# Score products that share a bank put last in each pair, and new orders of work on all engines

## The diff under test

In `scores`, the key products of a pair of heads are first collected, split at bank borders, and then issued in two passes: first all that do not lie in the shared bank for the group's third head, then those that do. The bias products follow as before. Before, the third head's product in the shared bank, with the semaphore wait ahead of it, came as the pair's second product. All the written lists of units (PE, ACT, DVE, POOL, SP) are replaced by new ones. The core of the diff:

```diff
+                def pieces(h, a, b):
+                    cuts = [a] + [x for x in range(a + 1, b) if (640 * place_in_scores(h) + x) % 512 == 0] + [b]
+                    return zip(cuts, cuts[1:])
+                def in_shared_bank(h, a):
+                    return h % 4 == 2 and (640 * place_in_scores(h) + a) // 512 == 2
                 def add(p, rows, h, a, b, lhsT, rhs, stop=False):
                     at, e = 640 * place_in_scores(h), h % 2
-                    for lo, hi in zip(cuts, cuts[1:]):
-                        bank = (at + lo) // 512
-                        if bank == 2 and h % 4 == 2 and shares and last_odd:
+                    bank = (at + a) // 512
+                    if in_shared_bank(h, a) and shares and last_odd:
                             last_odd.pop().then_inc(s_odd, 1)
                             PE.wait_ge(s_odd, 1 + SHARED.index((n, g)))
...
                         for c0, width, r in key_pieces(n):
                             for p, lo, hi in CHUNKS:
                                 a, b = max(c0, lo), min(c0 + width, hi)
                                 for e in range(2):
-                                    add(p, 64, 2 * j + e, a, b, Q[rows[e], p:p + 64], ...)
+                                    keys.append((p, 64, e, a, b, KT[rows[e], j, r + a - c0:r + b - c0]))
+                    for both_rows in (False, True):
+                        for p, count, e, a, b, k in keys:
+                            for lo, hi in pieces(2 * j + e, a, b):
+                                if both_rows == in_shared_bank(2 * j + e, lo):
+                                    add(p, count, 2 * j + e, lo, hi, Q[rows[e], p:p + count], k[:, lo - a:hi - a])
```

The repeated part of TensorE's list, for one tile:

```diff
-    Pc_21 Pk_21 Pa_21 S_21 st_20 Pv_21 V_20.1 Pb_21 g_19 Pz_21 p_19 Ph_22 S_21.1 g_19.1 p_19.1 Pq_22 wo_20 V_21 wo_20.1
+    Pc_21 Pk_21 st_20 Pa_21 S_21 Pv_21 V_20.1 Pb_21 Pz_21 g_19 S_21.1 g_19.1 p_19 Ph_22 p_19.1 Pq_22 wo_20 V_21 wo_20.1
```

In ScalarE's list (e are the exponentials, t the gate's tanh):

```diff
-    a_21 e_21 e_21.1 sqa_20 e_21.2 t_19 e_21.3 z_21 h_22 e_21.4 t_19.1 q_22
+    a_21 e_21 e_21.1 sqa_20 e_21.2 e_21.3 z_21 t_19 t_19.1 e_21.4 h_22 e_21.5 q_22
```

More of the change, by code:

```diff
@@ new lines @@
+    Pv_4 S_4.1 st_3 Pz_4 g_2 g_2.1 V_4 p_2 Ph_5 Pk_5 Pq_5 wo_3 p_2.1 S_5 wo_3.1 Pc_5 V_4.1 Pa_5 Pv_5 Ph_6 Pb_5 Pz_5 S_5.1 st_4 Pc_6 g_3 p_3 Pv_6 V_5 Pq_6 Pk_6 g_3.1 p_3.1 S_6 wo_4 Pa_6 wo_4.1
+    V_5.1 Pb_6 st_5 Ph_7 S_6.1 Pz_6 Pq_7 g_4 p_4 Pk_7 V_6 wo_5 wo_5.1 g_4.1 S_7 V_6.1 p_4.1 Pc_7 st_6 Pa_7 Pv_7 Pb_7 g_5 S_7.1 g_5.1 wo_6 p_5 wo_6.1 V_7 Ph_8 Pc_8 p_5.1 Pq_8 Pz_7 Pk_8 Pv_8 V_7.1
+    st_7 S_8 g_6 g_6.1 Pb_8 p_6 Pa_8 S_8.1 wo_7 wo_7.1 p_6.1 Pz_8 Ph_9 Pc_9 Pq_9 V_8 Pk_9 Pa_9 st_8 S_9 g_7 p_7 V_8.1 g_7.1 p_7.1 Pv_9 Pb_9 S_9.1 Ph_10 Pz_9 Pq_10 wo_8 V_9 wo_8.1 Pc_10 Pk_10 Pa_10
@@ new lines @@
+    S_10 st_9 Pv_10 V_9.1 Pb_10 g_8 Pz_10 p_8 S_10.1 g_8.1 Ph_11 p_8.1 Pq_11 wo_9 V_10 wo_9.1 Pc_11 Pk_11 Pa_11 S_11 st_10 Pv_11 V_10.1 Pb_11 g_9 Pz_11 p_9 S_11.1 g_9.1 Ph_12 p_9.1 Pq_12 wo_10
+    V_11 wo_10.1 Pc_12 Pk_12 st_11 Pa_12 S_12 Pv_12 V_11.1 Pb_12 g_10 Pz_12 p_10 S_12.1 g_10.1 Ph_13 p_10.1 Pq_13 wo_11 V_12 wo_11.1 Pc_13 Pk_13 st_12 Pa_13 S_13 Pv_13 V_12.1 g_11 p_11 g_11.1
+    Pb_13 p_11.1 Pz_13 Ph_14 S_13.1 V_13 wo_12 wo_12.1 Pq_14 Pc_14 Pk_14 Pa_14 st_13 S_14 Pv_14 Pb_14 V_13.1 Ph_15 Pz_14 g_12 p_12 S_14.1 Pc_15 g_12.1 p_12.1 V_14 Pq_15 wo_13 wo_13.1 Pk_15 Pv_15
@@ new lines @@
+    st_14 S_15 V_14.1 Pb_15 Pa_15 Pz_15 g_13 S_15.1 Ph_16 g_13.1 Pk_16 V_15 Pq_16 Pc_16 p_13 S_16 wo_14 V_15.1 p_13.1 wo_14.1 st_15 Pa_16 Pv_16 Pb_16 Ph_17 Pz_16 wo_15 S_16.1 wo_15.1 V_16 Pc_17
+    g_14 p_14 g_14.1 p_14.1 Pk_17 Pq_17 Pa_17 st_16 S_17 Pv_17 Pb_17 V_16.1 g_15 Ph_18 g_15.1 Pz_17 S_17.1 Pq_18 p_15 wo_16 p_15.1 wo_16.1 Pc_18 Pk_18 V_17 Pv_18 S_18 Pb_18 st_17 Pa_18 g_16 V_17.1
+    Pz_18 p_16 g_16.1 S_18.1 p_16.1 Pk_19 V_18 Ph_19 wo_17 wo_17.1 Pa_19 Pc_19 Pq_19 st_18 Pb_19 S_19 Pv_19 V_18.1 Pz_19 g_17 Pq_20 p_17 S_19.1 g_17.1 p_17.1 Ph_20 wo_18 Pc_20 V_19 wo_18.1 Pk_20
@@ new lines @@
+    st_19 Pa_20 S_20 Pv_20 V_19.1 Pb_20 Pz_20 g_18 S_20.1 g_18.1 p_18 Ph_21 p_18.1 Pq_21 wo_19 V_20 wo_19.1 Pc_21 Pk_21 st_20 Pa_21 S_21 Pv_21 V_20.1 Pb_21 Pz_21 g_19 S_21.1 g_19.1 p_19 Ph_22
+    p_19.1 Pq_22 wo_20 V_21 wo_20.1 Pc_22 Pk_22 st_21 Pa_22 S_22 Pv_22 V_21.1 Pb_22 Pz_22 g_20 S_22.1 g_20.1 p_20 Ph_23 p_20.1 Pq_23 wo_21 V_22 wo_21.1 Pc_23 Pk_23 st_22 Pa_23 S_23 Pv_23 V_22.1
+    Pb_23 Pz_23 g_21 S_23.1 g_21.1 p_21 Ph_24 p_21.1 Pq_24 wo_22 V_23 wo_22.1 Pc_24 Pk_24 st_23 Pa_24 S_24 Pv_24 V_23.1 Pb_24 Pz_24 g_22 S_24.1 g_22.1 p_22 Ph_25 p_22.1 Pq_25 wo_23 V_24 wo_23.1
@@ new lines @@
+    Pc_25 Pk_25 st_24 Pa_25 S_25 Pv_25 V_24.1 Pb_25 Pz_25 g_23 S_25.1 g_23.1 p_23 Ph_26 p_23.1 Pq_26 wo_24 V_25 wo_24.1 Pc_26 Pk_26 st_25 Pa_26 S_26 Pv_26 V_25.1 Pb_26 Pz_26 g_24 S_26.1 g_24.1
+    p_24 Ph_27 p_24.1 Pq_27 wo_25 V_26 wo_25.1 Pc_27 Pk_27 st_26 Pa_27 S_27 Pv_27 V_26.1 Pb_27 Pz_27 g_25 S_27.1 g_25.1 p_25 Ph_28 p_25.1 Pq_28 wo_26 V_27 wo_26.1 Pc_28 Pk_28 st_27 Pa_28 S_28
+    Pv_28 V_27.1 Pb_28 Pz_28 g_26 S_28.1 g_26.1 p_26 Ph_29 p_26.1 Pq_29 wo_27 V_28 wo_27.1 Pc_29 Pk_29 st_28 Pa_29 S_29 Pv_29 V_28.1 Pb_29 Pz_29 g_27 S_29.1 g_27.1 p_27 Ph_30 p_27.1 Pq_30 Pc_30
@@ new lines @@
+    e_5.1 a_5 scm_3 sqf_2 e_5.2 e_5.3 h_6 z_5 sqa_4 e_5.4 t_3 e_5.5 q_6 e_5.6 e_5.7 k_6 sqx_7 t_3.1 scx_7 e_6 e_6.1 sqc_5 a_6 e_6.2 sqf_3 sqm_4 e_6.3 scm_4 sqa_5 h_7 z_6 e_6.4 e_6.5 q_7 t_4 k_7
+    e_6.6 e_6.7 sqm_5 t_4.1 scm_5 sqc_6 e_7 e_7.1 sqa_6 a_7 sqf_4 sqx_8 e_7.2 e_7.3 scx_8 t_5 t_5.1 e_7.4 e_7.5 e_7.6 e_7.7 sqm_6 h_8 scm_6 sqf_5 z_7 q_8 sqx_9 k_8 sqc_7 scx_9 sqa_7 e_8 e_8.1 t_6
+    t_6.1 e_8.2 e_8.3 a_8 e_8.4 sqm_7 z_8 e_8.5 scm_7 h_9 e_8.6 sqf_6 e_8.7 q_9 k_9 sqc_8 sqx_10 a_9 t_7 e_9 scx_10 e_9.1 sqa_8 t_7.1 e_9.2 e_9.3 h_10 e_9.4 e_9.5 z_9 q_10 sqf_7 e_9.6 e_9.7 sqm_8
@@ new lines @@
+    sqx_11 k_10 scm_8 scx_11 sqc_9 a_10 e_10 e_10.1 sqa_9 e_10.2 t_8 e_10.3 z_10 e_10.4 t_8.1 h_11 e_10.5 q_11 e_10.6 sqf_8 e_10.7 sqm_9 sqc_10 sqx_12 k_11 scm_9 scx_12 a_11 e_11 e_11.1 sqa_10
+    e_11.2 t_9 e_11.3 z_11 e_11.4 t_9.1 h_12 e_11.5 q_12 e_11.6 sqf_9 e_11.7 sqm_10 sqc_11 sqx_13 k_12 scm_10 scx_13 a_12 e_12 e_12.1 sqa_11 e_12.2 e_12.3 t_10 z_12 e_12.4 t_10.1 h_13 e_12.5 q_13
+    e_12.6 sqf_10 e_12.7 sqm_11 sqc_12 sqx_14 k_13 scm_11 scx_14 a_13 e_13 e_13.1 t_11 e_13.2 sqa_12 e_13.3 t_11.1 z_13 h_14 sqf_11 e_13.4 sqc_13 e_13.5 sqx_15 sqm_12 e_13.6 q_14 scx_15 e_13.7
@@ new lines @@
+    k_14 scm_12 a_14 e_14 e_14.1 h_15 e_14.2 e_14.3 z_14 t_12 sqa_13 e_14.4 e_14.5 t_12.1 e_14.6 q_15 e_14.7 sqx_16 sqc_14 sqf_12 sqm_13 k_15 scm_13 scx_16 e_15 e_15.1 a_15 e_15.2 e_15.3 z_15
+    sqa_14 sqc_15 t_13 e_15.4 e_15.5 h_16 t_13.1 e_15.6 k_16 e_15.7 sqx_17 q_16 scx_17 e_16 e_16.1 sqa_15 a_16 e_16.2 vf_16 sqf_13 e_16.3 sqm_14 scm_14 z_16 h_17 e_16.4 e_16.5 sqc_16 t_14 sqm_15
+    t_14.1 e_16.6 sqx_18 k_17 e_16.7 scm_15 q_17 a_17 scx_18 sqf_14 e_17 e_17.1 sqa_16 t_15 e_17.2 h_18 e_17.3 t_15.1 z_17 q_18 e_17.4 sqx_19 e_17.5 sqc_17 e_17.6 sqm_16 e_17.7 k_18 scm_16 sqf_15
@@ new lines @@
+    scx_19 e_18 e_18.1 a_18 e_18.2 t_16 e_18.3 z_18 sqa_17 t_16.1 e_18.4 e_18.5 k_19 h_19 e_18.6 e_18.7 sqf_16 sqm_17 a_19 sqx_20 sqc_18 scm_17 q_19 scx_20 e_19 e_19.1 z_19 sqa_18 e_19.2 e_19.3
+    t_17 sqc_19 q_20 t_17.1 e_19.4 h_20 e_19.5 e_19.6 e_19.7 sqf_17 k_20 sqm_18 a_20 sqx_21 scm_18 e_20 e_20.1 scx_21 sqa_19 e_20.2 e_20.3 z_20 t_18 t_18.1 e_20.4 h_21 e_20.5 q_21 e_20.6 sqf_18
+    e_20.7 sqm_19 sqc_20 sqx_22 k_21 scm_19 scx_22 a_21 e_21 e_21.1 sqa_20 e_21.2 e_21.3 z_21 t_19 t_19.1 e_21.4 h_22 e_21.5 q_22 e_21.6 sqf_19 e_21.7 sqm_20 sqc_21 sqx_23 k_22 scm_20 scx_23 a_22
@@ new lines @@
+    e_22 e_22.1 sqa_21 e_22.2 e_22.3 z_22 t_20 t_20.1 e_22.4 h_23 e_22.5 q_23 e_22.6 sqf_20 e_22.7 sqm_21 sqc_22 sqx_24 k_23 scm_21 scx_24 a_23 e_23 e_23.1 sqa_22 e_23.2 e_23.3 z_23 t_21 t_21.1
+    e_23.4 h_24 e_23.5 q_24 e_23.6 sqf_21 e_23.7 sqm_22 sqc_23 sqx_25 k_24 scm_22 scx_25 a_24 e_24 e_24.1 sqa_23 e_24.2 e_24.3 z_24 t_22 t_22.1 e_24.4 h_25 e_24.5 q_25 e_24.6 sqf_22 e_24.7 sqm_23
+    sqc_24 sqx_26 k_25 scm_23 scx_26 a_25 e_25 e_25.1 sqa_24 e_25.2 e_25.3 z_25 t_23 t_23.1 e_25.4 h_26 e_25.5 q_26 e_25.6 sqf_23 e_25.7 sqm_24 sqc_25 sqx_27 k_26 scm_24 scx_27 a_26 e_26 e_26.1
@@ new lines @@
+    sqa_25 e_26.2 e_26.3 z_26 t_24 t_24.1 e_26.4 h_27 e_26.5 q_27 e_26.6 sqf_24 e_26.7 sqm_25 sqc_26 sqx_28 k_27 scm_25 scx_28 a_27 e_27 e_27.1 sqa_26 e_27.2 e_27.3 z_27 t_25 t_25.1 e_27.4 h_28
+    e_27.5 q_28 e_27.6 sqf_25 e_27.7 sqm_26 sqc_27 sqx_29 k_28 scm_26 scx_29 a_28 e_28 e_28.1 sqa_27 e_28.2 e_28.3 z_28 t_26 t_26.1 e_28.4 h_29 e_28.5 q_29 e_28.6 sqf_26 e_28.7 sqm_27 sqc_28
+    sqx_30 k_29 scm_27 scx_30 a_29 e_29 e_29.1 vf_29 sqa_28 e_29.2 e_29.3 z_29 t_27 t_27.1 e_29.4 h_30 sqc_29 e_29.5 sqx_31 q_30 scx_31 e_29.6 e_29.7 k_30 sqm_28 e_30 e_30.1 scm_28 e_30.2 vf_30
@@ new lines @@
+    W_42 u_0 m_1 taps_0 W_44 m_1.1 u_1 W_46 v_2 m_1.2 W_48 m_1.3 W_50 u_2 W_52 yv_0.1 W_54 taps_1 W_56 sa_0 m_1.4 W_58 sa_1 W_60 m_1.5 W_62 y_0 b_0 m_1.6 b_1 m_1.7 W_64 sz_0 yv_1 sz_1 rd_0 m_2
```

(72 more changed lines are left out.)

125 lines of the change are left out of this document (27 added, 98 removed).

## What the kernel has to compute

```python
z = rmsnorm(x) @ w_in                    # h, B, C, z_conv | q, k, v, z_att, 512 columns each
y_c = B * dwconv3_causal(C * h) * silu(z_conv)
s   = q k^T * HEAD_DIM**-0.5 + bias[clip(rel)]      # 8 heads of 64; own chunk of 64 and the 8 before it
y_a = softmax(s) @ v * silu(z_att)
x  += concat(rms(y_c), rms(y_a)) @ w_out
x  += sigmoid(rms(x) @ W_g) * (p @ W_p)
y   = rmsnorm(x)
```

## The kernel as it stood

| what | value |
|---|---|
| time, median of 3 runs | 924.17 us (920.91 to 924.25) |
| profiled execution, its own time | 929.27 us |
| its span, slowest of 8 cores | 928.2 us (cores 915.5 to 928.2) |
| mean granted TensorE clock of that core | 0.980 |
| PE busy | 871.5 us (94%), 13000 matmuls |
| DVE, ACT, POOL busy | 658.9, 585.3, 249.4 us |
| chain that ended last: PE, DMA, DVE, issue, ACT | 68%, 9%, 7%, 6%, 5% |

### One profiled run, no edit

How to read it: one execution, slowest core, us unless ns; L and a number is a source line. 1 busy time by engine, 2 the same in 40 slices (tenths; PEclk the granted TensorE clock), 3 DMA queues, 4 the chain that set the end, 5 groups by cost and what they waited for, 6 DMA issues and landing times.

```text
span 928.2 us, 34151 instructions; the slowest of 8 cores (915.5 to 928.2 us)
## 1 busy us (share of the span) xinstructions
PE 871.5 (94%) x13000; PEld 632.5 (68%) x13000; DVE 658.9 (71%) x1334; ACT 585.3 (63%) x1177; POOL 249.4 (27%) x434
## 2 busy tenths in 40 slices
...
GB/s 262 319 305 299 234 103 139 121 135 133 87 158 115 158 141 133 113 121 148 116 135 146 109 119 133 129 85 146 120 108 118 122 142 123 143 159 109 100 59 137
DMA packets 271298, 134.24 MB, mean 145 GB/s; under 512 B 249376, under 2 KB 257824, under 8 KB 267936
## 3 DMA queue, kind: packets, MB, share of 16 engines
...
## 4 chain that ended last, share of the span: by engine, by line
PE 68%; DMA 9%; DVE 7%; issue 6%; ACT 5%; SPq 2%; POOL 1%; DVEq 0%; ACTq 0%; POOLq 0%
PE bk L452 30%; PE bk L568 11%; PE bk L447 7%; PE scores L482 5%; PE bk L558 5%; PE bk L555 5%; PE bk L535 3%; PE bk L578 3%; DMA PT<-Pe 2%; DMA xr<-xa 2%; DMA xsT<-xsb 2%; ACT xsb L643 2%; DVE nm L901 1%; DVE zas L841 1%; ACT Pe L706 1%
## 5 line engine op out<-in xcount | busy, mean ns | idle before, releaser
L452 PE MATMUL bk<-xsT,Win 128*128 128x128 bf16 x6336 | 382.1, 220 | 13.7 <-DMA xsT<-xsb 5.3
L452 PEld LDWEIGHTS bk<-xsT,Win 128*128 128x128 bf16 x6336 | 365.5, 98 | 38.8 <-issue 18.7
L706 ACT ACTIVATE Pe<-scores,nm 128x640 bf16<-128x640 f32 (+4 forms) x264 | 200.3, 760 | 146.7 <-DVE nm L901 135.0
L901 DVE TENSOR_REDUCE nm<-scores 128x1 f32<-128x640 f32 (+4 forms) x264 | 200.5, 776 | 58.5 <-ACT Pe L706 43.7
L568 PE MATMUL bk<-Wg,late 128*128 128x512 bf16 x528 | 127.2, 387 | 7.0 <-DMA late<-late 6.2
L447 PE MATMUL bk<-Win,xsT 128*128 128x512 bf16 x528 | 125.4, 381 | 0.5 <-DVE u L856 0.5
L1079 POOL TENSOR_TENSOR xr<-xr,gt 128x512 f32<-128x512 f32 x64 | 82.3, 1290 | 114.7 <-DVE gt L957 114.5
L1028 POOL TENSOR_TENSOR st<-st,cst 128x1 f32<-128x1 f32 x98 | 26.4, 269 | 254.3 <-ACT late L712 105.6
L568 PEld LDWEIGHTS bk<-Wg,late 128*128 128x128 bf16 x528 | 49.2, 99 | 62.7 <-issue 12.9
L447 PEld LDWEIGHTS bk<-Win,xsT 128*128 128x128 bf16 x528 | 48.0, 98 | 49.7 <-issue 2.0
L555 PE MATMUL bk<-Wout,yc 128*128 128x512 bf16 x264 | 68.7, 383 | 1.1 <-DVE ca L883 0.9
...
## 6 DMA issues: line engine op xcount, KB each, us to landing
...
VC<-wa SPq DMA_DIRECT2D x5, 1024.0 KB, 10.7
...
```

The costliest lines, as they stand in the source:

```text
L452: i = T_.matmul(bank[:, 128 * j:128 * j + 128], lhsT=Win[:, d, f:f + 128], rhs=X[:, d, :], start=(d == 0), stop=(d == 7), skip_group_check ...
L706: S_.activation(out=Pe[:, j % 2, lo // 128:5, e, :], in_=score_rows[:, place_in_scores(h), lo:640].rearrange("p (b k) -> p b k", k=128), f ...
L901: V_.tensor_reduce(out=nm[:, n % 2, h:h + 1], in_=score_rows[:, place_in_scores(h), keys_from(n):640], axis=mybir.AxisListType.X, op=ALU.m ...
```

## A guess before measuring

TensorE, busy 315.46 of 320 us, was taken as the bound, so gains must come from holes in its stream. 8 + 3 = 11 us, less 2, gave 9 us saved: 915 us, range 904 to 924.

## On the chip

Faster: a run takes 1.1% less time than it did.

| | before | after |
|---|---|---|
| ratio of the times, 95% interval | | 0.9893 (0.9864 to 0.9922) |
| the profiled execution | 929.27 us | 914.31 us |
| its span, slowest core | 928.2 us | 913.3 us |
| median span of its eight cores | 922.0 us | 910.4 us |
| PE busy on the slowest core | 871.5 us | 859.1 us |

The ratio is that of undisturbed runs, since in some runs of either kernel one die had a lower granted clock. By the ratio the change takes 1.07%, about 9.9 us: 924.2 x 0.9893 = 914.3 us. The two profiled executions differ by more than that: the one of before (929.27 us) was among the slower of its kernel.

What follows compares the result with a forecast made beforehand.

Steps and rivals of the forecast that it cites:

- 8 us for the score products: TensorE's score groups: the wait moved behind other work saves 0.12 to 0.17 us per group, 7 to 10 us in all.
- 3 less 2 us for the lists: New unit lists: 3 us gained from the wait on zas, 2 us taken off for the second score group's smaller room.
- a hole of 0.17 us: Second head pair of a score group: 639.99 to 640.16 us, one quadrant at most works, waiting for the shared bank.
- 60 groups: Number of score groups, in 30 tiles sharing a bank, each taken to gain 0.12 to 0.17 us.
- 3 us for the wait on zas: Attention products no longer take the bank that VectorE's zas holds; that wait costs 4.9 us, of which 3 counted.
- 2 off for the second score group: 2 us deducted from the 11 us sum, since the second score group now has less room.
- Counted as nothing: Irregular orders at both ends of the kernel: could give or take 3 us, entered as zero.
- The rival: Second score group waits 0.9 us for the fourth exponential in some 24 tiles: 22 us, about 936 us; slower (over 0.5%) 0.13.

## Looking back

### Why the prediction came true, and which of its steps did not

**The total.** Forecast were 915 us (904 to 924); by the measured ratio of 0.9893 the kernel takes 914.3 us. The sum was 8 us for the score products and 3 less 2 us for the lists; measured were 4.9 and 5.0 us. One step was 3 us too high and the other 4 us too low, and they cancelled, so the hit is partly luck.

**The mechanism in the score group was right.** The prediction read a hole of 0.17 us in the second pair of heads, made by the wait for the earlier head's last product into the shared bank. The second pair went from 0.73 to 0.57 us. With the wait alone put back at the head of the pair, and the new order of products kept, the second pair starts 0.17 us late again (0.62 us behind the first instead of 0.45 us) and the kernel is at 0.9945 of before instead of 0.9893. The Trainium skill ("TensorEngine Tiling (Array Packing)", section "Gotcha 1: PSUM Pressure") states the rule behind the wait: different row tiles cannot use the same PSUM bank at once, and software must keep them apart. No run here shows that it is needed. What it costs where it stands early, the runs do show.

**The count was wrong: "60 groups".** The prediction multiplied 0.12 to 0.17 us by 60 groups and got 7 to 10 us. Put on top of the new lists, the reordered products bring 4.9 us (0.9946 to 0.9893), with some 3 us of doubt. Two of six positions of the band in its ring of key blocks never had the hole: there the band is cut at 384 or 256 keys, the products ahead of the shared bank are many already in the old order, and the second pair takes 0.53 us in the kernel before as well. In the trace of the kernel before 40 groups, those of 20 tiles, had the hole, and their second pairs are 0.11 to 0.16 us longer than after. With the old lists kept, even those bring only 1.7 us (ratio 0.9982, 0.9954 to 1.0011), as the tile's first group stands ahead of a wait for VectorE, which grew from 0.27 to 0.42 us: time saved ahead of a wait for another engine is waited out.

**The lists were undersized.** The prediction counted 3 us for the wait on zas (what VectorE makes of the gate-a projection, whose bank the attention products need), nothing for the ends, and took 2 off for the second score group. The new lists alone, with the old order of products, give 5.0 us (0.9946). In the nine tiles 20 to 28 they save 4.2 us by the traces (234.3 to 230.1 us from the first score group of tile 20 to that of tile 29). A wait of 0.27 us by the profile's column was 0.42 us in the distance between the starts of what stands before and behind it, and it would have grown with every other saving. The lists of several engines are needed for it: moving the statistics ahead of gate-a, with the reordered products, removes the wait on zas and puts 9.5 us of waits for ScalarE's squares in its place (ratio 1.0032 where the products alone gave 0.9982). In tiles 23 to 28 that is neither gain nor loss; the loss lies in tile 9, with one wait of 3.5 us and a projection at half the clock behind it. Moving one exponential ahead of the copy of the queries as well, from tile 10 on, takes 0.6 us out of each of tiles 23 to 28 (0.9922 in all), and these are then as fast as after.

**"Counted as nothing" for the irregular parts was wrong in its parts.** Stages of the profiled executions, medians of the eight cores, from the starts of score groups. "Products alone" is the kernel with only the score products reordered, "lists alone" that with only the new lists:

| stage | before | products alone | lists alone | after |
|---|---|---|---|---|
| to tile 8 | 236.3 | 231.5 | 233.1 | 231.7 |
| tiles 8 to 19 | 319.7 | 318.7 | 325.2 | 326.2 |
| tiles 20 to 28 | 234.3 | 234.5 | 230.1 | 228.7 |
| tiles 29 to 31 | 71.5 | 71.0 | 70.5 | 70.0 |
| from tile 32's scores to the end | 60.4 | 58.9 | 55.6 | 54.0 |

The new lists gain 4.8 us at the end and lose 5.5 us in tiles 8 to 19. The loss is not at the sample tile (16): tiles 15 to 19 take 137.8 us before and 138.0 us after. It lies in tile 8, which takes 26.9 to 27.0 us in every kernel with the new lists and 24.9 us in every one with the old, and in tile 11, which takes 26.4 us before, 30.4 us with the lists alone and 30.9 us after. In tile 11's first score group TensorE stands still with no releaser in the profile, on all eight cores at the same product: for 1.0 to 3.6 us with the lists alone and for 1.8 to 4.5 us after. PE after, on core 1:

```profile
311.60 0.36 PE L488 MATMUL scores<-T,both 64*64 64x128 bf16 x12
315.35 0.22 PE L488 MATMUL scores<-T,both 64*64 64x64 bf16 x4 [3.38 <-issue]
315.59 0.24 PE L554 MATMUL bk<-ones,sqc 128*128 128x1 bf16 x4
315.69 3.56 PE L447 MATMUL bk<-Win,xsT 128*128 128x512 bf16 x8
```

The projection behind the stop takes 3.56 us instead of 1.89 us: from 317 to 319 us the granted clock was 0.50, the level of 1.2 GHz. So the stop costs about 3.4 + 1.7 = 5 us on this core, as much as the score products bring. Its cause is open. Right ahead of it SyncE spends 8.5 to 11.3 us on two transposes of exponentials, where before it spends 5.6 to 6.5 us; whether one makes the other is not shown.

At the end, the last gate waits for its input. PE's waits from 845 us on, before (core 3) and after (core 1):

```profile
PE bk L568 <- DMA late<-late: 5.6, 1, 5.6
PE bk L578 <- ACT gt L728: 1.7, 1, 1.7
PE bk L555 <- DVE ca L883: 0.9, 1, 0.9
```

```profile
PE bk L588 <- ACT gt L738: 4.7, 2, 2.9
PE bk L578 <- DMA late<-late: 2.2, 1, 2.2
```

The last transposed input costs 3.4 us less of TensorE's time, and the gate's tanh 3.0 us more, so that these two nearly cancel. Another part is the clock: before, two gate units behind a wait took 3.39 and 3.57 us at a granted clock of 0.51 and 0.50, after only one did (3.52 us), and the others took 1.89 us. What is left of the 4.8 us has not been followed up. Each column is one execution. To tile 8 even the two kernels with the old lists differ by 4.8 us, so nothing can be read from that row.

**The rival did not come.** The prediction priced at 22 us the case that the second score group, now 7.6 us behind the first, has to wait for the first group's fourth exponential. In the trace after, the first group's end and the second's start are 7.72 us apart (635.80 to 643.52) with no wait between: the exponentials were done in time, and in the whole trace of that core the scores wait for an exponential once, for 0.2 us. The price had a small slip: the fourth exponential ended 8.65 us behind the first group (649.37 less 640.72) and not 8.5 us, which would have made the price 25 us. A failure of this kind did come up in an experiment, for other units: the statistics, moved forward without ScalarE's list, waited for the squares.

**The main cause.** The kernel is faster by 9.9 us since TensorE, busy over 98% of the time in the regular tiles, lost two of its holes: the wait inside the score group (4.9 us; with the wait alone put back 4.8 us are lost again) and the wait for other engines between the score group and the attention products (with what else the lists do, 5.0 us). How the 9.9 us are shared depends on the order of counting: the products bring 1.7 us on the old lists and 4.9 us on the new, the lists 5.0 us on the old products and 8.2 us on the new (0.9982 to 0.9893).
